# Outputs of a state-space scan in pairs on opposite halves of TensorE, and GpSimd at work in a stick-breaking stage

**Profiler page.** How to read it: one execution, slowest core, us unless ns; L and a number is a source line. 1 busy time by engine, 2 the same in 40 slices (tenths; PEclk the granted TensorE clock), 3 DMA queues, 4 the chain that set the end, 5 groups by cost and what they waited for, 6 DMA issues and landing times.

```text
span 3452.3 us, 46202 instructions
## 1 busy us (share of the span) xinstructions
PE 3351.5 (97%) x19360; PEld 2658.9 (77%) x19360; DVE 1643.1 (48%) x2754; ACT 744.5 (22%) x1571; POOL 1871.8 (54%) x1459
## 2 busy tenths in 40 slices
PE   8999999999999999999999998999999999999998
PEld 7768788886778788888788787788887776778886
DVE  6554433548444434342532755562436757541223
ACT  2241101246420112000102531110012134220001
POOL 7526567631266666766664003776766511756663
PEclk9999999999999999999999999999999999999999
DMA  5213334220033333333233002332235533413221
GB/s 178 76 31 104 134 105 140 82 86 26 26 109 116 116 135 110 110 122 98 86 98 104 8 3 93 122 98 98 86 98 179 190 103 130 158 62 100 95 98 37
DMA packets 253679, 340.74 MB, mean 99 GB/s; under 512 B 9760, under 2 KB 186144, under 8 KB 250912
## 3 DMA queue, kind: packets, MB, share of 16 engines
q1 hardware_dynamic: 230960, 301.51, 26.9%
q10 hardware_dynamic: 22512, 36.28, 3.0%
HBM read 308.15 MB, written 25.43 MB: 97 GB/s over the span
## 4 chain that ended last, share of the span: by engine, by line
PE 87%; DVE 7%; POOL 2%; ACT 2%; DMA 1%; issue 1%; ACTq 0%; SPq 0%; DVEq 0%; POOLq 0%
PE bank L125 85%; PE bank L128 2%; POOL wlo L148 1%; DVE scr L148 1%; POOL whi L155 1%; DMA raw<-in_w_mlp_in 1%; DVE al L158 0%; DMA raw<-in_w_mlp_out 0%; DVE st L163 0%; POOL raw L148 0%; DVE macc L158 0%; ACT L143 0%; DVE rb L148 0%; DVE x L148 0%; DVE BK L148 0%
## 5 line engine op out<-in xcount | busy, mean ns | idle before, releaser
L155 POOL TENSOR_SCALAR whi<-raw 128x1024 fp32r<-128x1024 f32 x481 | 548.6, 1158 | 1510.0 <-PE bank L125 815.4
L148 POOL TENSOR_TENSOR wlo<-raw,whi 128x512 fp32r<-128x512 f32 x962 | 1303.3, 1386 | 20.1
L125 PE MATMUL bank<-ah,whi 128*128 128x512 f32 x2408 | 958.8, 398 | 14.9 <-DVE al L158 8.0
L125 PE MATMUL bank<-ah,wlo 128*128 128x512 f32 x2408 | 951.7, 395 | 0.0
L125 PE MATMUL bank<-al,whi 128*128 128x512 f32 x2408 | 939.8, 395 | 0.9 <-DVE al L158 0.9
L125 PEld LDWEIGHTS bank<-ah,whi 128*128 128x128 f32 x2408 | 452.0, 188 | 134.5 <-DVE al L158 10.1
L125 PEld LDWEIGHTS bank<-al,whi 128*128 128x128 f32 x2408 | 451.1, 187 | 111.9 <-DVE al L158 1.8
L125 PEld LDWEIGHTS bank<-ah,wlo 128*128 128x128 f32 x2408 | 451.9, 188 | 110.6 <-issue 0.2
L125 PE MATMUL bank<-hh,whi 128*128 128x512 f32 x1040 | 412.5, 397 | 0.3 <-POOL wlo L148 0.3
L125 PE MATMUL bank<-hl,whi 128*128 128x512 f32 x1040 | 410.8, 395 | 0.0
L125 PE MATMUL bank<-hh,wlo 128*128 128x512 f32 x1040 | 410.7, 395 | 0.0
(11 more groups left out here) (447 smaller groups left out, 3953.0 us busy)
## 6 DMA issues: line engine op xcount, KB each, us to landing
raw<-in_w_in SPq DMA_DIRECT2D x34, 1024.0 KB, 5.4
raw<-in_w_mlp_in SPq DMA_DIRECT2D x32, 1024.0 KB, 5.6
raw<-in_w_mlp_out SPq DMA_DIRECT2D x32, 1024.0 KB, 7.4
raw<-in_w_ada SPq DMA_DIRECT2D x24, 1024.0 KB, 5.2
raw<-in_ffn_w_gate SPq DMA_DIRECT2D x22, 1024.0 KB, 5.4
raw<-in_ffn_w_up SPq DMA_DIRECT2D x22, 1024.0 KB, 5.4
raw<-in_ffn_w_down SPq DMA_DIRECT2D x22, 1024.0 KB, 5.0
raw<-in_w_ffn_in SPq DMA_DIRECT2D x22, 1024.0 KB, 5.0
```

What stands on the lines that cost most here:

```text
L125: return self.eng.matmul(out, lhsT, rhs, start=start, stop=stop, skip_group_check=True)
L148: return IDLE if self.eng is None else self.eng.tensor_tensor(out, a, b, op)
L155: return self.eng.tensor_scalar(out, a, s1, s2, op0, op1)
```

**Timings so far.**

- time, median of 3 (lowest to highest): 3454.55 us (3453.99 to 3455.97)
- profiled execution: own time, span: 3454.14 us, 3452.3 us
- mean granted TensorE clock: 0.991
- TensorE busy: 3351.5 us (97%)
- VectorE busy: 1643.1 us (48%)
- ScalarE busy: 744.5 us (22%)
- GpSimd busy: 1871.8 us (54%)
- chain that ended last: TensorE 87%, VectorE 7%, GpSimd 2%, ScalarE 2%

**Reference program.**

```python
def stick_breaking(q, k, v):                 # per head, blocks of 128
    z = einsum('bhqd,bhkd->bhqk', q, k) / sqrt(dh)
    causal = key_pos[None, :] < q_pos[:, None]
    log_beta = log_sigmoid(z)
    log_one_minus = where(causal, log_beta - z, 0.0)
    after = cumsum(log_one_minus, reverse=True) - log_one_minus
    w = where(causal, exp(log_beta + after), 0.0)
    return einsum('bhqk,bhkd->bhqd', w, v)

def s5_branch(u, ...):                       # h_t = lam_bar * h_(t-1) + b_bar u_t
    y = einsum('gcp,lbgp->lbgc', c_mat, h).real
    y = gelu(y + d_skip * u)
    return y * sigmoid(y @ w_glu + b_glu)

merged = sigmoid(g_sb) * (stick_breaking(q, k, v) @ w_sb_up) \
       + sigmoid(g_ssm) * (s5_branch(u, ...) @ w_ssm_up)
```

**Modification.** The outputs of a piece are made in one step (4) where there were two (3 and 4). They go to one bank, two channel groups to each half of the array's columns, with the products of the halves alternating. H is waited for behind the first products, and the five unread products ahead of them are gone. One copy takes both halves out of PSUM. The turning back was 8 transposes and is 16 products with a 64x64 identity, on opposite quarters of the array in turn.

GpSimd takes three kinds of work from VectorE: the mask of the weights' diagonal block, the running sums `rs` and their copies, and the second of the two components of the state (three operations of six). TensorE waits for VectorE's diagonal of its own pair, and for GpSimd's sums of the pair before.

```diff
--- before.py
+++ after.py
@@ -348,8 +348,11 @@
         s.wait_ge(*self.stored.now())
 
     def gpsimd(self, g):
-        G, j = self.G, 0
+        G, j, stick = self.G, 0, True
         for i, (kind, src, kt, nw, after, gain) in enumerate(self.loads):
+            if kind == "ssm" and stick:
+                stick = False
+                self.stick_pool(g)
             if kind != "split":
                 continue
             m, slot = kt * nw, i % self.NRAW
@@ -2468,8 +2471,8 @@
         self.st_t.update({n: [far[f"{n}{i}"] for i in range(4)] for n in ("sp", "mb")})
         self.st_t["lw"] = [far[f"{n}{i}"] for n in ("lw", "lv") for i in range(4)]
         self.U4 = [t["yM"], far["U1"], far["U0"], far["U1"]]
-        rest = self.tiles_at(R + 6 * 8192, R + 6 * 8192 + 4 * NSSM + 3200, dict(H0=[4, 65], H1=[4, 65], Y1=[8, 4, 32]))
-        self.H, self.Y1 = [rest["H0"], rest["H1"]], rest["Y1"][0:64]
+        rest = self.tiles_at(R + 6 * 8192, R + 6 * 8192 + 4 * NSSM + 3200, dict(H0=[4, 65], H1=[4, 65], Y1=[8, 2, 32]))
+        self.H, self.Y1 = [rest["H0"], rest["H1"]], rest["Y1"]
         self.tables = self.nc.dram_tensor("tables_3", (4, 3, 128, 2048), F).ap()
         self.mrg3 = self.merge_tiles(R + 4 * 6144, end, 0, [None, t["yS"]])
         self.layout_norms()
@@ -2858,8 +2861,8 @@
         self.stream(e, bank, 14).then_inc(*self.st_a.give(P, "st", "unread", 1))
         self.barrier(e, P, "stick", True)
         assert Clock.draft or self.n_split % 3 == self.MERGE_SLOT, self.n_split
-        first = lambda: [P.at("st", "a", 31), P.at("ssm", 2, "y", 1)]
-        second = lambda: [D.at("st", "lw", 31), P.at("ssm", 3, "y", 1)]
+        first = lambda: [P.at("st", "a", 31), P.at("ssm", 2, "y")]
+        second = lambda: [D.at("st", "lw", 31), P.at("ssm", 3, "y")]
 
         def glu():
             self.lin(e, "glu", A["w_glu_3"][0], 0, 4, [128 * n for n in range(4)],
@@ -2990,7 +2993,7 @@
                 e.wait_ge(*free)
                 self.stream(e, b, 12).then_inc(*self.st_a.give(P, "st", "unread", 0))
             for i, h in units:
-                e.wait_ge(*D.at("st", "weight", i))
+                e.wait_ge(*self.G.at("st", "weight", i))
             for i, h in units:
                 e.mm(o[self.half_of(h), 128 * j:512], v[:, j, 64 * h:64 * h + 64], T["lw"][i % 8][:, 0:n], j == 3,
                      j == 0).then_inc(*P.up("st", "v", i))
@@ -3001,7 +3004,9 @@
                 e.wait_ge(*free)
                 if j == 2 and i == units[0][0]:
                     self.stream(e, b, 4 if g > 3 else 12)
-                e.wait_ge(*D.at("st", "sums", i))
+                e.wait_ge(*D.at("st", "diagonal", i))
+                if j < 3:
+                    e.wait_ge(*self.G.at("st", "later", i - 2))
                 t = e.mm(b[:, 0:n], self.c("after"), T["mb"][i % 4][:, 0:n], True, j == 3)
                 if j < 3:
                     t = e.mm(b[:, 128:n], self.ones, T["rs"][(i - 2) % 8][:, 128 * (j + 1):512], False, True)
@@ -3068,12 +3073,6 @@
     def stick_dve(self, d):
         P, C, D, T = self.P, self.C, self.D, self.st_t
 
-        def values(g, units, j, n):
-            for i, h in units:
-                w = T["lw"][i % 8][:, 0:128]
-                d.wait_ge(*C.at("st", "weight", i))
-                d.tt(w, w, self.c("before"), MUL).then_inc(*D.up("st", "weight", i))
-
         def after(g, units, j, n):
             for i, h in units:
                 w = T["lw"][i % 8][:, 0:n]
@@ -3088,6 +3087,7 @@
                 d.wait_ge(*C.at("st", "ln", i))
                 if i > 3:
                     d.wait_ge(*P.at("st", "a", i - 4))
+                    d.wait_ge(*self.G.at("st", "later", i - 4))
                 if i > 7:
                     d.wait_ge(*P.at("st", "v", i - 8))
                 d.stt(mb[:, 0:n], bank[:, 0:n], 0.0, s[:, 0:n], MAX, ADD).then_inc(*D.up("st", "mass", i))
@@ -3097,21 +3097,49 @@
                 mb = T["mb"][i % 4]
                 d.wait_ge(*D.at("st", "mass", i))
                 d.tt(mb[:, 0:128], mb[:, 0:128], self.c("before"), MUL).then_inc(*D.up("st", "diagonal", i))
-            for i, h in units:
-                mb, r, p = T["mb"][i % 4], T["rs"][i % 8], T["rs"][(i - 2) % 8]
-                d.wait_ge(*D.at("st", "diagonal", i))
-                if j:
-                    d.wait_ge(*P.at("st", "a", i - 6) if i > 7 else (None, 0))
-                    d.cp(r[:, 128 * j:128 * j + 128], mb[:, 0:128]).then_inc(*D.up())
-                    if j < 3:
-                        d.tt(r[:, 128 * (j + 1):512], mb[:, 128:n], p[:, 128 * (j + 1):512], ADD).then_inc(*D.up())
-                D.mark("st", "sums", i)
         for x in self.H:
             d.set(x[:, :, 0:1], 0.0).then_inc(*self.D.up())
         def early(s):
             if 16 <= s < 19:
                 self.low_of_branch_dve(d, "mrg3", self.mrg3, 0, self.m3["yS"], [s - 16])
-        self.stick_steps((3, values), (2, after), (1, sums), (None, lambda s: self.ssm_dve(d, s)), (None, early))
+        self.stick_steps((2, after), (1, sums), (None, lambda s: self.ssm_dve(d, s)), (None, early))
+
+    def stick_pool(self, g):
+        P, C, D, G, T = self.P, self.C, self.D, self.G, self.st_t
+
+        def values(_, units, j, n):
+            for i, h in units:
+                w = T["lw"][i % 8][:, 0:128]
+                g.wait_ge(*C.at("st", "weight", i))
+                g.tt(w, w, self.c("before"), MUL).then_inc(*G.up("st", "weight", i))
+
+        def sums(_, units, j, n):
+            for i, h in units:
+                mb, r, p = T["mb"][i % 4], T["rs"][i % 8], T["rs"][(i - 2) % 8]
+                if j:
+                    g.wait_ge(*D.at("st", "diagonal", i))
+                    g.wait_ge(*P.at("st", "a", i - 6) if i > 7 else (None, 0))
+                    if j < 3:
+                        g.wait_ge(*G.at("st", "later", i - 2))
+                        g.tt(r[:, 128 * (j + 1):512], mb[:, 128:n], p[:, 128 * (j + 1):512], ADD).then_inc(*G.up())
+                    g.ts(r[:, 128 * j:128 * j + 128], mb[:, 0:128], 1.0, MUL, 0.0, ADD).then_inc(*G.up())
+                G.mark("st", "later", i)
+
+        def state(s):
+            j = self.ssm_piece(s, 2)
+            if j is None:
+                return
+            js, q3 = slice(4 * j, 4 * j + 4), lambda ap: ap.rearrange("p (q m) -> p q m", q=4)
+            hr, hi = (q3(self.scr.tiles[1][:, 256 * n:256 * n + 256]) for n in range(2))
+            h, w = self.H[1][:, :, 1:65], q3(self.rb[:, 256:512])
+            g.wait_ge(*D.at("ssm", j, "scan"))
+            if j:
+                g.wait_ge(*P.at("ssm", j - 1, "y"))
+            g.tt(h, hr, self.m3["T1"][:, js, :], MUL).then_inc(*G.up())
+            g.tt(w, hi, self.m3["T0"][:, js, :], MUL).then_inc(*G.up())
+            g.wait_ge(*G.now())
+            g.tt(h, h, w, ADD).then_inc(*G.up("ssm", j, "H"))
+        self.stick_steps((3, values), (1, sums), (None, state))
 
 
 
@@ -3369,7 +3397,7 @@
             e.wait_ge(*self.P.at("tables", 3, "KS", 1))
             e.wait_ge(*self.tab_out["WC"].at(3))
         if j == 3:
-            e.wait_ge(*self.P.at("ssm", 1, "y", 1))
+            e.wait_ge(*self.P.at("ssm", 1, "y"))
         for k in range(4):
             for q in range(4):
                 e.dma(self.U4[j][32 * k:32 * k + 32, q, k:512],
@@ -3382,10 +3410,11 @@
         if j is not None:
             b, free = self.st_m.take("ssm", j, "turned")
             e.wait_ge(*free)
-            e.wait_ge(*C.at("ssm", j, "y", 1))
+            e.wait_ge(*C.at("ssm", j, "y"))
             for i in range(8):
-                t = e.tr(b[:, 64 * i:64 * i + 64], self.Y1[:, i, :, :].rearrange("p q c -> p (q c)"),
-                         self.ident[0:64, 0:64])
+                for hs in (self.half_of(0), self.half_of(1)):
+                    t = e.mm(b[hs, 64 * i:64 * i + 64], self.Y1[hs, i, :, :].rearrange("p q c -> p (q c)"),
+                             self.ident[hs, hs], True, True)
             t.then_inc(*P.up("ssm", j, "turned"))
         j = self.ssm_piece(s, 1)
         if j is not None:
@@ -3406,42 +3435,39 @@
                                  self.U4[j][:, q, 7 - 4 * bl:512:8], bl == 0, bl == 1)
             t.then_inc(*P.up("ssm", j, "in"))
             self.raw_free[at] = P.now()
-        for q2 in range(2):
-            j = self.ssm_piece(s, 3 + q2)
-            if j is None:
-                continue
+        j = self.ssm_piece(s, 4)
+        if j is not None:
             at, U4 = self.ssm_at, self.U4[j]
             TM = self.raw[at[1] % self.NRAW][:, :].rearrange("p (q b n) -> p q b n", q=4, b=2)
             WC = self.raw[at[2] % self.NRAW][:, :].rearrange("p (r q n) -> p r q n", r=2, q=4)
-            b, free = self.st_m.take("ssm", j, "y", q2)
+            b, free = self.st_m.take("ssm", j, "y")
             e.wait_ge(*free)
-            if q2 == 0:
-                self.stream(e, b, 5)
-            e.wait_ge(*D.at("ssm", j, "H"))
             for i in (1, 2):
```

(49 more changed lines are left out.)

**Predicted.** Neither TensorE nor VectorE alone was taken to bound the stick-breaking stretch, but their alternating chain: 2.7 us net times four rounds is 11 us, less about 1 us for GpSimd's later start, giving 3444.5 us, range 3435 to 3455 us.

**Effect.** About level: a run takes 0.14% less time than it did.

The changed kernel took 3448.58 us (median of 22 runs, 3443.89 to 3455.12) against 3454.52 us for the kernel before (22 runs, 3447.42 to 3460.5). The ratio is 0.9986 with a 95% interval of 0.9980 to 0.9992: faster by 0.14%. That is about 5 us (5.9 us between the medians), half of the 10 us forecast.

The account below looks back on a forecast made before the run.

Parts of the forecast that it names:

- the case that had 0.25: Whole kernel: time within 0.2% of the kernel before, chance 0.25; slower had 0.09.
- The stage as four rounds: Stick-breaking stretch: VectorE 14.2 us, then TensorE 14.72 us, one round of 29 us for each of the scan's four pieces.
- VectorE's half falls by 2.7 us a round: VectorE's half of each round: masks 0.8, sums and copies 1.6, state 1.3 us off; 1 us lost beside GpSimd.
- 1.6 us of running sums and copies: VectorE's half of a round: four running-sum additions (0.33 us for a wide one) and copies beside them leave the chain.
- I count nothing: TensorE's half: outputs about 3.5 us before and in pairs; unread products and turning back (mostly) sheltered; zero gain or loss.
- One microsecond for GpSimd's late start on the next weights: GpSimd's work on the next weights: it starts later, which costs about 1 us of the gain.
- The sum: Whole kernel: net 2.7 us times four rounds is 11 us, less about 1 us for GpSimd's later start: gain 10 us.
- The other side of the bet: VectorE's some 68 SBUF-only operations: 0.3 us lost on each, 20 us lost against 15 us gained, 3460 us; slower had 0.09.

**Why the prediction was right on the side, and twice too high on the time.**

The prediction was 3444.5 us, 10 us less than before, with a chance of 0.66 that the kernel is faster by over 0.2%. It came 0.14% faster, in the case that had 0.25. "The stage" is the stick-breaking stage, from ScalarE's last copy of V to the first product of the merge; the merge is what follows, up to the feed-forward layer's long run of products.

The main cause of the outcome: the change shortens the stick-breaking stage by 10.3 us (126.3 us to 116.0 us), and the fall of TensorE's clock in the idle time that it opens gives 5.9 to 7.7 us of that back. With ten unread products in that idle time the stage took 116.2 us, against 123.7 and 121.9 us in two profiles of the changed kernel, and the kernel took 3444.09 us where the changed one took 3448.06 us on the same chip.

- **The stage as four rounds, in each of which first VectorE and then TensorE sets the pace: right.** It holds after the change. A round took 29.0 us before, 28.3 and 29.3 us after it with a fall of the clock, and 26.6 us without one.
- **VectorE's half falls by 2.7 us a round, 3.7 us taken off and 1 us lost to GpSimd: near enough.** It fell by 2.4 us (14.23 to 11.86 us). What was 0.3 us too high is the part taken off: of the 1.6 us of running sums and copies only 1.3 us stood on the chain, since TensorE started before the last addition was done. The loss came out at 1.05 us a round. The groups of the stage show it, the first three before and the next three after (busy us, mean ns):

```profile
L179 DVE TENSOR_TENSOR_SCAN scr<-rho,scr 128x256 f32<-128x256 f32 x8 | 5.1, 678 | 0.1
L148 DVE TENSOR_TENSOR rb<-scr,T 128x256 f32<-128x256 f32 x8 | 3.4, 422 | 0.1
L148 DVE TENSOR_TENSOR H<-H,rb 128x256 f32<-128x256 f32 x8 | 3.4, 426 | 0.3
L179 DVE TENSOR_TENSOR_SCAN scr<-rho,scr 128x256 f32<-128x256 f32 x8 | 6.0, 792 | 0.1
L148 DVE TENSOR_TENSOR rb<-scr,T 128x256 f32<-128x256 f32 x4 | 3.4, 838 | 0.0
L148 DVE TENSOR_TENSOR H<-H,rb 128x256 f32<-128x256 f32 x4 | 3.3, 830 | 0.1
```

- Eight scans lost 0.11 us each, four products and four sums of the state 0.4 us each, 4.2 us in all. The Trainium skill, "GPSIMD Engine Reference", section Specifications, says that GpSimd shares its SBUF interfaces with VectorE and contends with its instructions that have two SBUF inputs. The trace agrees: these have two, while masses of 384 columns, with one of their inputs in PSUM, took 0.54 us beside GpSimd's mask of the weights and 0.55 us before.
- **"I count nothing" for the paired outputs and the unread products: the step that failed, twice over.** First, the five unread products were counted as mere work in the shadow of VectorE. They kept the clock up. Without them and the outputs beside them TensorE was idle for 2.6 us and 1.0 us of a round (2.1 us and 0.2 us of the first), then ran at 1.2 GHz (granted clock 0.50) for some 3.5 us, and its half took 16.4 to 17.5 us where it had taken 14.72 us (in the last round 17.0 and 17.3 us, against 15.59 us without a fall). Such falls came four times in one execution and three times in another. The Trainium skill, "TensorE: Matmul & The Clock Gate", section What's actually happening, has the clock throttled by default, with activity to release it, and two states, 1.2 and 2.4 GHz. The windows agree, with 0.50 behind the idle time and 1.00 after more work.
- Second, the half of the outputs made a step earlier was sheltered only as long as VectorE's half was 14.2 us. In the kernel before, TensorE ended it, and the values behind it, at 2856.88 us, and VectorE's half ended at 2856.95 us:

```profile
2852.93 1.14 PE L125 MATMUL bank<-raw,U 128*64 128x256 f32 x4 [0.82 <-DVE H L148]
...
2856.50 0.38 PE L125 MATMUL bank<-lw,v 128*64 128x128 f32 x2
```

- With GpSimd's part alone, unpaired outputs and the clock at 1.00, the stage took 123.1 us, 3.2 us less than before; it takes 116.0 us with pairs and no fall. With the pairs alone it took 132.6 us. So neither part is worth the 10.3 us of both: GpSimd's part needs the outputs out of its way, and they are worth 7 us only together with it.
- **One microsecond for GpSimd's late start on the next weights: not shown.** The merge behind the stage took 144.8 and 143.9 us in the changed kernel, 143.5 and 143.8 us with unread products and 142.8 us with GpSimd's part alone, against 141.2 us in the one profile of the kernel before. GpSimd starts the first split 8.9 us ahead of the merge where it was 11.4 us, and its splits now fall beside VectorE's four multiplications by the gate of the state-space branch: 5.32 us where they took 3.54 us. After that a gate's load is waited for up to 5.8 us. But with the pairs alone the first split starts 11.4 us ahead and the multiplications took 3.56 us, as before, and the merge still took 144.6 us. So the late start isn't the whole cause, and its share stays open. In two of these profiles 1.5 us are another fall of the clock, behind an idle time of 2.3 and 2.9 us of TensorE. The same run of products follows, in the kernel before, in the first profile of the changed one, and with the pairs alone:

```profile
2982.70 61.98 PE bank L125 x338
2972.33 63.51 PE bank L125 x338
2992.58 63.52 PE bank L125 x338
```

- **The sum.** 11 us for the stage was close to the 10.3 us without falls. Of these 9.5 us are the four rounds', 2.3 to 2.5 us each. The two masks that had taken 2.58 us beside GpSimd's splits left the chain at the end of the stage too, but that end became only 0.7 us shorter. That the sum came so close rests on the pairs having made room for GpSimd's part, for which the prediction had counted nothing. With the falls and the longer merge taken off, the first profile gives 10.3 - 7.7 - 3.5 = -0.9 us, a loss, and the second 10.3 - 5.9 - 2.6 = 1.8 us. The times say a gain of 5 us. The number of falls in an unprofiled execution isn't known, nor the spread of the kernel before in this part; 3 to 6 us of the measured gain are not located.
- **The other side of the bet**, that 0.3 us of contention on each of 68 VectorE operations makes it 3460 us, didn't come: the scans and the state lost 4.2 us in the whole stage, not 20 us. GpSimd's operations here are short, and VectorE's operations that read PSUM kept their time.

**What to carry to other kernels.**

Products that nobody reads, or work in the shadow of another engine, may be what keeps TensorE's clock up. Before you remove them, add up TensorE's idle time in that place and read the granted clock of the stretch behind it, not the mean of the kernel (0.992 here, after 0.991 before). Two paths that meet at the same moment hide each other. Before you count work as sheltered, read by how much it is, and move both paths or neither. When two parts of a change are joined, run each alone: here one gave 3.2 us, the other lost 6.3 us, and both together with the clock held gave 10.

**What the runs showed of the hardware.**

- The same idle time does not always bring a fall of the clock. With gaps of 1.25 and 1.0 us in each of three like rounds of one execution, the clock fell to 0.51 in one and held in the others. With gaps of 2.1 and 0.2 us, in the first round of the changed kernel, it fell in one execution and held in the other. With 2.6 and 1.0 us it fell in all six rounds of the two, and with 1.0 us behind ten unread products in none of three. What decides between like rounds is not shown.
- A fall cost 1.4 to 2.8 us of longer products each time.
- The turning back with twice as many, smaller products on opposite quarters of the array took 1.15 us for 32 records, where the 8 transposes before took 0.69 us: half a microsecond more. The row is from the timeline of the changed kernel.

```profile
2862.58 1.15 PE L125 MATMUL bank<-cst,Y 64*64 64x64 f32 x32
```

- A copy of 128x128 by `tensor_scalar` cost GpSimd 371 ns in the mean, and up to 0.68 us beside VectorE's scans, against 0.30 us where VectorE stood idle, so the contention runs both ways.
